# Products for the softmax maxima on 64 rows of TensorE, two heads at a time on its two row halves

## The chip, the cores and the metric

The kernel runs on one core of one Trainium2 chip. The metric is the device time of one execution in microseconds; a run's time is read beside the times of the kernel before. The engines are TensorE (PE; its weight loads are PEld), VectorE (DVE), ScalarE (ACT), GpSimd (POOL) and SyncE (SP), which issues the transfers. TensorE multiplies by a stationary operand of up to 128 rows by 128 columns, which a weight load (LDWEIGHTS) puts into its array, and streams the moving operand through.

## The reference, cut to what matters

One step of a trunk of two layers over 128 context tokens and 512 latent tokens. The layer that the change touches is the odd one, whose middle is windowed attention with 16 query heads in 4 groups (one KV head each), head size 64, a window of 128 latent tokens, 256 cached tokens and one sink per head:

```
def banded_attend(q, k, v, ck, cv, scale, sink):
    ...
    s_loc = jnp.where(allowed, einsum('bhgnqd,bhnkd->bhgnqk', qb, kb) * scale, NEG)
    s_ctx = einsum('bhgnqd,bhkd->bhgnqk', qb, ck) * scale
    s_sink = broadcast(sink)
    p = jax.nn.softmax(jnp.concatenate([s_ctx, s_loc, s_sink], -1), axis=-1)
```

The context tokens attend to the 128 context keys alone, with the same sink.

## The kernel before

The whole program is one stream per engine, ordered by plans that are written out by hand; the engines wait for each other by semaphores. The two feed-forward parts of each layer, with weights split into a high and a low half (`w_hi`, `w_lo`, three products each, L2189 and L2218), take most of the time. The attention of the odd layer is the stage `pe_swa`, `act_swa`, `dve_swa`, between the input projection (`pe_odd_in`) and the output projection.

Its operands are kept in two halves as well, a rounded one (fp32r) and the rest. `q_two` has for each head 128 rows: the 64 rounded rows and the 64 rows of the rest. The rounded rows of an even head lie in rows 0 to 63 and those of an odd head in rows 64 to 127, the rest in the other 64. `k_hi` holds the rounded keys twice, in rows 0 to 63 and again in 64 to 127; `k_lo` likewise the rest. One product over 128 rows so gives (rounded + rest of the query) times rounded key.

The work is cut into groups. A group is one KV head (4 query heads) and one tile of 128 queries: 4 KV heads by 4 latent tiles n = 0 to 3 and, beside n = 0, the context tile (n = -1): 20 groups in 16 steps. A latent tile sees 2 (n = 0 and 3) or 3 local key blocks and 2 cached ones, the context tile 1 block: 76 blocks. For each group, in this order:

- four *units*, one per head i (`pe_unit`, `dve_unit`): the scores of 128 queries against all their keys, laid queries by keys, only for the row's maximum. On TensorE: the local keys (L931, 256 or 384 columns), the window's masks, added as products of `ident_b` and `causal_b` in bf16 (L933 for the left edge, L936 for the right; 128 columns each), and the 256 cached keys (L937); for the context tile one product of 128 columns (L927). Unit u uses PSUM banks 0 and 1 or 2 and 3, by turns, and waits until VectorE has read unit u - 2 (`unit_read`). VectorE reduces each unit to a maximum (L1099) and after the fourth forms the negated maximum against the sink and a diagonal of it (L1103, L1106, L679; `fresh_max`).
- for each key block, `scores` (keys by queries for all four heads: the diagonal L985, `k_hi` L987, `k_lo` L988, at an edge a mask L990), an exponential on ScalarE (L1081), and `values` (L999: four float32 products of 65 columns, each of which the hardware does in two, so 8 loads and 8 matmuls).
- the division (L1174 to L1177), a flip of the result (L1006), and its two halves `hx_hi` (ScalarE, L1089) and `hx_lo` (VectorE, L1183).

`swa_plan` gives one order for all engines. The units of the next step are drawn ahead into the present one: with four units to come, two go behind the second block's values or scores and two behind the third's; a step of n = 3 has eight to come (the next KV head's n = 0 and its context tile) and sets four and four. The first eight units of the plan (`SWA_FIRST`) are done in `pe_odd_in`, ahead of the projection's last 48 products.

Elsewhere in the program, 64-row products stand in one place, L1336 in the mLSTM stage: groups of products on one half of the rows and then on the other, between 128-row products (L615 before, the transposes L1324 behind).

Of the kernel before, what the change touches and what calls it, by code (L numbers as in the profile page):

```python
# [22 lines left out]
P = 128  # L23
# [5 lines left out]
PAST = 256  # L29
# [95 lines left out]
def swa_plan():  # L125

    steps = swa_groups()
    units = [[("unit", g, i) for g in step for i in range(4)] for step in steps] + [[]]
    rows, late = [], {0: {1: ("turn", 8), 3: ("turn", 9)}, 1: {0: ("halve", 8), 2: ("halve", 9)}}
    for t, step in enumerate(steps):  # L130
        own = [(g, j) for g in step for j in range(len(g["blocks"]))]
        per = -(-len(units[t + 1]) // (len(own) - 2))
        for i, block in enumerate(own):
            rows.append((block, units[t + 1][(i - 1) * per:i * per] if i else [], late.get(t, {}).get(i)))
    plan, before, turning, low = list(units[0]), None, [], []
    start = len(plan)
    for block, ahead, extra in rows + [(None, [], None)] * 3:
        plan += [("low", g, 0) for g in low]
        low = []
        if block:  # L140
            plan.append(("scores",) + block)
        ending = []
        if before:
            plan.append(("values",) + before)
            if before[1] == len(before[0]["blocks"]) - 1:
                ending = [before[0]]
        plan += ahead
        if extra:
            plan.append((extra[0], None, extra[1]))
        for g in turning:  # L150
            plan.append(("flip", g, 0))
            low.append(g)
        turning, before = ending, block
    return plan, start


def build(nc, io, upto=6):

    with ExitStack() as ctx:
# [754 lines left out]

            return (512 - P, 512) if g["n"] < 0 else (512 - g["local"], 512 + PAST)

        def pe_unit(pe, g, i):

            u, h = 4 * g["g"] + i, g["h"]
            if i == 0:  # L920
                pe.wait_ge(k_ready, 4)
                pe.wait_ge(q_ready, 2 * h + 2)
            if u >= 2:
                pe.wait_ge(unit_read, u - 1)
            bank, query = 2 * (u % 2), q_two[:, 4 * h + i, g["q0"]:g["q0"] + P]
            if g["n"] < 0:
                nc.tensor.matmul(ps[:, bank, 512 - P:512], query, k_hi[:, h, 0:CTX], start=True,  # L927
                                 stop=True).then_inc(unit_done, 1)
                return
            a, k0 = 512 - g["local"], g["k0"]  # L930
            nc.tensor.matmul(ps[:, bank, a:512], query, k_hi[:, h, k0:k0 + g["local"]], start=True, stop=False)  # L931
            if g["lo"] < g["n"]:
                nc.tensor.matmul(ps[:, bank, a:a + P], ident_b[:], causal_b[:, 0, 0, :], start=False,  # L933
                                 stop=g["hi"] == g["n"] + 1)
            if g["hi"] > g["n"] + 1:
                nc.tensor.matmul(ps[:, bank, 512 - P:512], ident_b[:], causal_b[:, 1, 0, :], start=False, stop=True)  # L936
            nc.tensor.matmul(ps[:, bank + 1, 0:PAST], query, k_hi[:, h, T:], start=True, stop=True).then_inc(unit_done, 1)  # L937

        def pe_odd_in(pe, chunk, product):

            for q in range(2):
                pe.wait_ge(lo_done, chunk + 2 + q + 1)
                for c in ((0, 1, 2, 3, 4), (4, 0, 1, 2, 3))[q]:
                    if q == 0 and c == 4:
                        pe.wait_ge(odd_out, 2)
                    rows, width = slice(c * P, (c + 1) * P), KV_HEADS * HEAD
                    for t in range(KT // 2):
                        cols = slice(t * width, (t + 1) * width)
                        for a, w in ((hx_hi, w_hi), (hx_hi, w_lo), (hx_lo, w_hi)):
                            first = q == 0 and t == 0 and a is hx_hi and w is w_hi  # L950
                            last = nc.tensor.matmul(ps[:, v_bank(c), 0:width], a[:, 4 * q + t, rows], w[:, q, cols],
                                                    start=first, stop=q == 1 and t == 3 and a is hx_lo)
                    if q == 1 and c != 3:
                        last.then_inc(v_done, 1)
                last.then_inc(w_used, 1)
            for b in range(2, 6):
                for q in range(2):
                    pe.wait_ge(lo_done, chunk + 2 * b + q + 1)
                    if q == 0 and b < 4:
                        pe.wait_ge(v_filled, 1 if b == 2 else CHUNKS)  # L960
                    elif q == 0:
                        pe.wait_ge(odd_out, 2 * (b - 2))
                    product(4 * (b % 2) + 2 * q, q, hx_hi, hx_lo, 0, 8, True, True)
                    if b == 5 and q == 0:
                        pe.wait_ge(odd_out, 8)
                        for _, g, i in SWA_PLAN[0:SWA_FIRST]:
                            pe_unit(pe, g, i)
            pe.wait_ge(odd_out, 10)

        def pe_swa(pe):  # L970

            for kind, g, x in SWA_PLAN[SWA_FIRST:]:
                if kind == "unit":
                    pe_unit(pe, g, x)
                elif kind == "scores":
                    b, h = g["b"] + x, g["h"]
                    kcol, _, side = g["blocks"][x]
                    if x == 0:
                        pe.wait_ge(fresh_max, g["g"] + 1)
                    if b >= 2:  # L980
                        pe.wait_ge(w_p_ready, b - 1)
                    out = ps[:, 4 + b % 2, :]
                    by_head = out.rearrange("p (i q) -> p i q", q=P)
                    queries = q_two[:, 4 * h:4 * h + 4, g["q0"]:g["q0"] + P]
                    nc.tensor.matmul(out, ones_r[:], diag_o[:, g["g"] % 4].rearrange("p i q -> p (i q)"),  # L985
                                     start=True, stop=False)
                    nc.tensor.matmul(by_head, k_hi[:, h, kcol:kcol + P], queries, start=False, stop=False)  # L987
                    ins = nc.tensor.matmul(by_head, k_lo[:, h, kcol:kcol + P], queries, start=False, stop=side is None)  # L988
                    if side is not None:
                        ins = nc.tensor.matmul(out, ident_b[:], causal_b[:, side].rearrange("p i q -> p (i q)"),  # L990
                                               start=False, stop=True)
                    ins.then_inc(w_st_ready, 1)
                elif kind == "values":
                    b, last = g["b"] + x, x == len(g["blocks"]) - 1
                    pe.wait_ge(w_p_ready, b + 1)
                    if x == 0 and g["g"] >= 2:
                        pe.wait_ge(w_done, g["g"] - 1)
                    for i in range(4):
                        ins = nc.tensor.matmul(ps[:, 6 + g["g"] % 2, i * (HEAD + 1):(i + 1) * (HEAD + 1)],  # L999
                                               prob_o[:, b % 4, i * P:(i + 1) * P], v_aug[:, g["blocks"][x][1], g["h"], :],  # L1000
                                               start=(x == 0 and i == 0), stop=last and i == 3)
                    ins.then_inc(w_pv_done, 1)
                elif kind == "flip":
                    pe.wait_ge(w_scaled, g["g"] + 1)
                    for pair in range(2):
                        ins = nc.tensor.transpose(ps[:, 6 + g["g"] % 2, pair * P:(pair + 1) * P],  # L1006
                                                  o_tok[:, g["g"] % 2, 2 * pair:2 * pair + 2, :].rearrange("p i d -> p (i d)"),
                                                  ident[:])
                    ins.then_inc(w_flipped, 1)
# [120 lines left out]
        def dve_odd_in(dve, chunk):  # L1130
# [16 lines left out]
            for b in range(2, 6):  # L1147
# [8 lines left out]
                if b == 5:  # L1156
                    for _, g, i in SWA_PLAN[0:SWA_FIRST]:
                        dve_unit(dve, g, i)
                if b > 2:
                    dve_low_query(dve, n)  # L1160
                    dve_low_query(dve, n + 1)
                split_lo(dve, chunk + 2 * b + 3, 1, 8)

        def dve_swa(dve):

            for kind, g, x in SWA_PLAN[SWA_FIRST:]:
                if kind == "unit":
                    dve_unit(dve, g, x)
                elif kind == "values" and x == len(g["blocks"]) - 1:
                    par = g["g"] % 2  # L1170
                    sums = ps[:, 6 + par, 0:4 * (HEAD + 1)].rearrange("p (i d) -> p i d", d=HEAD + 1)
# [1325 lines left out]
```

## Time and profile before

| what | us |
|---|---|
| median of 3 runs | 2759.65 |
| lowest and highest run | 2758.34, 2760.72 |
| span of the profiled execution | 2755.2 |
| TensorE busy in it | 2631.6 |
| VectorE busy | 1495.7 |
| ScalarE busy | 1044.2 |

The profiled execution has its own time, the span from its first instruction to its last; the device time of the runs holds what lies around the span as well, and their median is 4.45 us above it. The rows further down are from this execution. A matmul's row gives its start and a duration that includes its way through the array, so that the durations of neighbours overlap; what a product costs in a stream is the distance from its start to that of the next. Where several like instructions follow each other they stand in one row, with x and their number.

### The profile page before, as it was taken

The numbers are of one execution on the slowest core, as the hardware profiler recorded it, in microseconds if no ns is written. First come the engines' busy times: TensorE is split into PE (matmuls) and PEld (weight loads), VectorE is DVE, ScalarE is ACT, GpSimd is POOL, SyncE is SP. The second block draws the span as 40 slices with busy tenths as digits, with TensorE's granted clock in tenths as the row PEclk, the third lists the DMA queues.
The fourth block names the chain that finished last, engine by engine and source line by source line (L and its number), as shares of the span: only waits on it lengthen the run. The fifth ranks groups of instructions, "written<-read, shape, count | busy, mean of one in ns | idle before, by whom it ended". The sixth has DMA issues, their size and how long they took to land.

```text
span 2755.2 us, 41342 instructions
## 1 busy us (share of the span) xinstructions
PE 2631.6 (96%) x16891; PEld 2493.4 (90%) x16915; DVE 1495.7 (54%) x2411; ACT 1044.2 (38%) x1590; POOL 3.7 (0%) x5
## 2 busy tenths in 40 slices
PE   6999999999987999999999999999989989999998
PEld 6999999896557899999998999998978879999998
DVE  6888434634556477743467774346555446322334
ACT  4333334444553452223455222345333255222332
POOL 0000000000000000000000000000000000000000
PEclk7999999999999999999999999999989999999999
DMA  6666234321000165523446552343310024322344
GB/s 242 211 201 207 83 126 148 131 77 32 1 24 16 54 208 183 190 88 116 148 138 212 180 181 85 124 148 123 95 40 1 1 62 130 100 76 71 111 149 136
DMA packets 87770, 320.17 MB, mean 116 GB/s; under 512 B 12487, under 2 KB 16599, under 8 KB 87127
## 3 DMA queue, kind: packets, MB, share of 16 engines
q1 hardware_dynamic: 87638, 318.37, 35.7%
q8 instruction: 88, 1.44, 0.2%
q14 instruction: 44, 0.35, 0.0%
HBM read 312.44 MB, written 3.23 MB: 115 GB/s over the span
## 4 chain that ended last, share of the span: by engine, by line
PE 85%; DVE 7%; ACT 3%; issue 2%; DMA 1%; SPq 1%; another core or an unknown queue 0%; DVEq 0%; ACTq 0%
PE ps L2189 43%; PE ps L2218 29%; PE ps L999 2%; PE ps L755 2%; DVE w_lo L417 1%; PE ps L608 1%; ACT w_hi L411 1%; DMA w_raw<-in_ffn_gu 1%; PE ps L2252 1%; PE ps L985 1%; DVE hx_lo L1986 1%; DVE xsq L1977 1%; PE ps L556 1%; PE ps L988 1%; PE ps L987 1%
## 5 line engine op out<-in xcount | busy, mean ns | idle before, releaser
L417 DVE TENSOR_TENSOR w_lo<-w_raw,w_hi 128x1024 fp32r<-128x1024 f32 (+1 forms) x384 | 521.1, 1358 | 902.6 <-ACT w_hi L411 901.5
L411 ACT CAST w_hi<-w_raw 128x1024 fp32r<-128x1024 f32 (+1 forms) x384 | 444.0, 1157 | 1208.6 <-PE ps L2189 714.1
L2189 PE MATMUL ps<-hx_hi,w_hi 128*128 128x320 f32 x2688 | 613.7, 309 | 11.7 <-DVE hx_lo L1536 5.7
L2189 PE MATMUL ps<-hx_hi,w_lo 128*128 128x320 f32 x2688 | 612.5, 308 | 0.0
L2189 PE MATMUL ps<-hx_lo,w_hi 128*128 128x320 f32 x2688 | 612.2, 308 | 0.0
L2189 PEld LDWEIGHTS ps<-hx_hi,w_hi 128*128 128x128 f32 x2688 | 451.0, 188 | 13.0 <-issue 7.5
L2189 PEld LDWEIGHTS ps<-hx_lo,w_hi 128*128 128x128 f32 x2688 | 450.8, 188 | 0.0
L2189 PEld LDWEIGHTS ps<-hx_hi,w_lo 128*128 128x128 f32 x2688 | 450.8, 188 | 0.0
L2218 PE MATMUL ps<-hh_hi,w_hi 128*128 128x320 f32 x1408 | 435.1, 309 | 3.0 <-DVE hh_lo L2081 3.0
L2218 PE MATMUL ps<-hh_hi,w_lo 128*128 128x320 f32 x1408 | 433.0, 308 | 0.0
L2218 PE MATMUL ps<-hh_lo,w_hi 128*128 128x320 f32 x1408 | 433.0, 308 | 0.0
L2218 PEld LDWEIGHTS ps<-hh_hi,w_hi 128*128 128x128 f32 x1408 | 263.8, 187 | 4.7 <-issue 4.0
L2218 PEld LDWEIGHTS ps<-hh_lo,w_hi 128*128 128x128 f32 x1408 | 263.8, 187 | 0.6
L2218 PEld LDWEIGHTS ps<-hh_hi,w_lo 128*128 128x128 f32 x1408 | 263.8, 187 | 0.0
L2218 PE MATMUL ps<-hx_hi,w_hi 128*128 128x320 f32 x672 | 220.5, 328 | 23.3 <-DVE hx_lo L1986 14.5
L2218 PE MATMUL ps<-hx_lo,w_hi 128*128 128x320 f32 x672 | 212.0, 315 | 0.0
L2218 PE MATMUL ps<-hx_hi,w_lo 128*128 128x320 f32 x672 | 211.8, 315 | 0.0
L2218 PEld LDWEIGHTS ps<-hx_hi,w_hi 128*128 128x128 f32 x672 | 129.8, 193 | 39.5 <-DVE hx_lo L1986 13.7
L2218 PEld LDWEIGHTS ps<-hx_lo,w_hi 128*128 128x128 f32 x672 | 130.9, 195 | 0.5
L2218 PEld LDWEIGHTS ps<-hx_hi,w_lo 128*128 128x128 f32 x672 | 130.6, 194 | 0.0
L1914 DVE SCALAR_TENSOR_TENSOR ada_junk<-ring_a,cond_b 128x1024 f32<-128x1024 f32 x96 | 117.1, 1220 | 3.7 <-DVE ring_a L1914 0.5
L1914 DVE SCALAR_TENSOR_TENSOR ring_a<-ring_a,cond_b 128x1024 f32<-128x1024 f32 x96 | 117.1, 1220 | 0.0
(300 smaller groups left out, 2626.0 us busy)
## 6 DMA issues: line engine op xcount, KB each, us to landing
w_raw<-in_ffn_gu SPq DMA_DIRECT2D x212, 512.0 KB, 3.6
w_raw<-in_ffn_dn SPq DMA_DIRECT2D x128, 704.0 KB, 4.1
ring_a<-in_ada_w SPq DMA_DIRECT2D x96, 512.0 KB, 4.5
ada_top<-in_ada_w SPq DMA_DIRECT2D x32, 512.0 KB, 4.6
w_raw<-in_even_in SPq DMA_DIRECT2D x16, 512.0 KB, 3.6
w_raw<-in_odd_in SPq DMA_DIRECT2D x12, 512.0 KB, 4.5
first_a<-in_ada_w SPq DMA_DIRECT2D x8, 512.0 KB, 11.9
w_raw<-in_even_out SPq DMA_DIRECT2D x8, 512.0 KB, 3.6
```

Source lines behind the costliest of these rows:

```text
L411: nc.scalar.copy(w_hi[:, slot, 0:tiles * P], w_raw[:, slot, 0:tiles * P]).then_inc(hi_done, 1)
L417: nc.vector.tensor_tensor(w_lo[:, slot, 0:tiles * P], w_raw[:, slot, 0:tiles * P], w_hi[:, slot, 0:tiles * P], ALU.subtract).then_inc(lo_d ...
L556: ins = nc.tensor.matmul(ps[:, bank + n, 0:b - a], w_qb[:, k, tile * P:(tile + 1) * P], pa[:, k, a:b], start=(k == 0), stop=(k == 1))
L608: nc.tensor.matmul(ps[:, 6 + two, :], value_ones(x, h), prob_e[:, b % 3, :], start=(x == 0), stop=(x == 5)).then_inc(e_pv, 1)
L755: last = nc.tensor.matmul(ps[:, tok_bank(which, c), :], a[:, 2 * i + k, c * P:(c + 1) * P], w[:, q, cols], start=i == 0 and k == 0 and a i ...
L985: nc.tensor.matmul(out, ones_r[:], diag_o[:, g["g"] % 4].rearrange("p i q -> p (i q)"), start=True, stop=False)
L987: nc.tensor.matmul(by_head, k_hi[:, h, kcol:kcol + P], queries, start=False, stop=False)
L988: ins = nc.tensor.matmul(by_head, k_lo[:, h, kcol:kcol + P], queries, start=False, stop=side is None)
L999: ins = nc.tensor.matmul(ps[:, 6 + g["g"] % 2, i * (HEAD + 1):(i + 1) * (HEAD + 1)], prob_o[:, b % 4, i * P:(i + 1) * P], v_aug[:, g["bloc ...
L1914: ins = nc.vector.scalar_tensor_tensor(out=product, in0=tile, scalar=1.0, in1=cond_b[:, ci, :], op0=ALU.mult, op1=ALU.mult, accum_out=mods ...
L2189: last = nc.tensor.matmul(ps[:, out_bank + h, 0:TH], w, a[:, k, h * TH:(h + 1) * TH], start=(start and w is wh and a is hi), stop=(stop an ...
L2218: last = nc.tensor.matmul(ps[:, bank, 0:TH], w, a[:, k0 + t, half(h)], start=first and t == 0 and w is wh and a is hi, stop=last_chunk and ...
```

## The change

The products for the maxima contract the 64 rounded rows of the query and the key alone, so the rest of the query no longer enters the maximum. Two heads (i and i + 1) form a pair: the even head's products use rows 0 to 63 and the odd head's rows 64 to 127. In a pair the two local products come first, then the two cached ones, then the masks of the first head and of the second; the masks stay products over 128 rows. Each head's last product raises `unit_done`. A pair waits for `unit_read` to reach u, the number of all units before it, instead of u - 1 for each unit. The plan has pairs in place of units, and VectorE does its two reductions in a row, as it did.

```
-    units = [[("unit", g, i) for g in step for i in range(4)] for step in steps] + [[]]
+    pairs = [[("units", g, i) for g in step for i in (0, 2)] for step in steps] + [[]]
...
-        per = -(-len(units[t + 1]) // (len(own) - 2))
+        at = [1 + j * (len(own) - 2) // max(len(pairs[t + 1]), 1) for j in range(len(pairs[t + 1]))]
...
-        def pe_unit(pe, g, i):
+        def pe_units(pe, g, i):
...
+            tiles = []
+            for e in range(2):
+                rows = slice(64 * e, 64 * e + 64)
+                tiles.append((2 * e, q_two[rows, 4 * h + i + e, g["q0"]:g["q0"] + P], k_hi[rows, h, :]))
             if u >= 2:
-                pe.wait_ge(unit_read, u - 1)
-            bank, query = 2 * (u % 2), q_two[:, 4 * h + i, g["q0"]:g["q0"] + P]
+                pe.wait_ge(unit_read, u)
             if g["n"] < 0:
...
+                for bank, query, keys in tiles:
+                    nc.tensor.matmul(ps[:, bank, 512 - P:512], query, keys[:, 0:CTX], start=True,
+                                     stop=True).then_inc(unit_done, 1)
                 return
             a, k0 = 512 - g["local"], g["k0"]
...
+            for bank, query, keys in tiles:
+                nc.tensor.matmul(ps[:, bank, a:512], query, keys[:, k0:k0 + g["local"]], start=True, stop=False)
+            for bank, query, keys in tiles:
+                nc.tensor.matmul(ps[:, bank + 1, 0:PAST], query, keys[:, T:], start=True, stop=True)
+            for bank, query, keys in tiles:
+                if g["lo"] < g["n"]:
+                    ins = nc.tensor.matmul(ps[:, bank, a:a + P], ident_b[:], causal_b[:, 0, 0, :], start=False,
+                                           stop=g["hi"] == g["n"] + 1)
+                if g["hi"] > g["n"] + 1:
+                    ins = nc.tensor.matmul(ps[:, bank, 512 - P:512], ident_b[:], causal_b[:, 1, 0, :], start=False, stop=True)
+                ins.then_inc(unit_done, 1)
...
                 if kind == "units":
                     dve_unit(dve, g, x)
+                    dve_unit(dve, g, x + 1)
```

## Rows read from the trace of the kernel before

**Rows 1.** The page: span, and busy time of the engines.

```profile
span 2755.2 us, 41342 instructions
...
PE 2631.6 (96%) x16891; PEld 2493.4 (90%) x16915; DVE 1495.7 (54%) x2411; ACT 1044.2 (38%) x1590; POOL 3.7 (0%) x5
```

**Rows 2.** Timeline of PE and PEld: start, us, engine, line; a 384-column spaced pair.

```profile
2070.34 0.19 PEld L931 LDWEIGHTS ps<-k_hi,q_two 128*128 128x128 f32 x1
...
2070.64 0.23 PE L933 MATMUL ps<-causal_b,ident_b 128*128 128x128 bf16 x1
2070.70 0.22 PE L936 MATMUL ps<-causal_b,ident_b 128*128 128x128 bf16 x1
...
2071.41 0.38 PE L1006 MATMUL ps<-ident,o_tok 128*128 128x128 f32 x2
...
2073.13 0.42 PE L931 MATMUL ps<-k_hi,q_two 128*128 128x384 f32 x1
```

**Rows 3.** Timeline of PE, a 256-column spaced pair and what follows.

```profile
2094.78 0.36 PE L931 MATMUL ps<-k_hi,q_two 128*128 128x256 f32 x1
...
2095.59 0.40 PE L985 MATMUL ps<-diag_o,ones_r 128*128 128x512 f32 x1
```

**Rows 4.** Timeline of DVE, the reductions of the pair of rows 2.

```profile
2071.13 1.56 DVE L1099 TENSOR_REDUCE maxes<-ps 128x1 f32<-128x640 f32 x2 [1.51 <-PE ps L937]
```

**Rows 5.** Timeline of PE and PEld around L1336 in the mLSTM stage.

```profile
801.99 0.28 PE L615 MATMUL ps<-prob_e,v_six 128*128 128x128 f32 x1
...
802.19 0.18 PEld L1336 LDWEIGHTS ps<-mqk 64*128 64x128 f32 x1
...
802.74 0.30 PEld L1336 LDWEIGHTS ps<-mqk 64*128 64x128 f32 x4
...
803.30 0.75 PEld L1336 LDWEIGHTS ps<-mqk 64*128 64x128 f32 x6
...
805.69 0.27 PE L1336 MATMUL ps<-mqk 64*128 64x128 f32 x1
...
805.89 0.14 PEld L1324 LDWEIGHTS ps<-ident,mqk 128*128 128x128 f32 x1
```

**Rows 6.** Timeline of PE and PEld at a boundary; in brackets idle time before, and its releaser.

```profile
2102.06 0.19 PEld L931 LDWEIGHTS ps<-k_hi,q_two 128*128 128x128 f32 x1
...
2103.48 0.39 PE L931 MATMUL ps<-k_hi,q_two 128*128 128x256 f32 x1 [0.42 <-DVE maxes L1099]
...
2104.55 0.38 PE L1006 MATMUL ps<-ident,o_tok 128*128 128x128 f32 x2
...
2107.38 0.45 PE L985 MATMUL ps<-diag_o,ones_r 128*128 128x512 f32 x1
```

**Rows 7.** Timeline of DVE at the same boundary.

```profile
2102.73 2.71 DVE L1099 TENSOR_REDUCE maxes<-ps 128x1 f32<-128x512 f32 x4 [1.17 <-PE ps L937]
...
2106.35 0.42 DVE L1183 TENSOR_TENSOR hx_lo<-ps,hx_hi 128x256 fp32r<-128x256 f32 x1
2106.68 0.48 DVE L1099 TENSOR_REDUCE maxes<-ps 128x1 f32<-128x128 f32 x2
```

**Rows 8.** Windows: stretch, busy us of each engine, granted clock PEclk, DMA share, GB/s.

```profile
2004.00:2014.20 10.20, 8.13 (x29) 7.30 (x30) 8.96 (x19) 0.00 (x0) 0.00 (x0) 0.50 0.10 26
2038.20:2041.60 3.40, 3.40 (x14) 2.57 (x14) 2.07 (x3) 0.37 (x1) 0.00 (x0) 0.50 0.00 0
884.00:892.00 8.00, 5.00 (x34) 4.50 (x33) 3.65 (x4) 4.25 (x8) 0.00 (x0) 1.00 0.17 41
```

**Rows 9.** Timeline of PE, DVE and PEld at the start.

```profile
2005.01 0.58 PE L931 MATMUL ps<-k_hi,q_two 128*128 128x256 f32 x1 [4.34 <-DVE maxes L1099]
...
2006.09 1.36 DVE L1099 TENSOR_REDUCE maxes<-ps 128x1 f32<-128x512 f32 x2 [0.53 <-PE ps L937]
...
2009.08 0.33 PEld L2189 LDWEIGHTS ps<-hx_hi,w_hi 128*128 128x128 f32 x1
```

**Rows 10.** Timeline of PE, after the eight units' groups have started.

```profile
2037.05 0.41 PE L999 MATMUL ps<-v_aug,prob_o 128*128 128x65 f32 x2 [1.84 <-DVE hx_lo L1183]
```

More of the change, by code:

```diff
@@ L131, in swa_plan @@
         own = [(g, j) for g in step for j in range(len(g["blocks"]))]
-        per = -(-len(units[t + 1]) // (len(own) - 2))
+        at = [1 + j * (len(own) - 2) // max(len(pairs[t + 1]), 1) for j in range(len(pairs[t + 1]))]
         for i, block in enumerate(own):
-            rows.append((block, units[t + 1][(i - 1) * per:i * per] if i else [], late.get(t, {}).get(i)))
-    plan, before, turning, low = list(units[0]), None, [], []
+            rows.append((block, [pair for j, pair in zip(at, pairs[t + 1]) if j == i], late.get(t, {}).get(i)))
+    plan, before, turning, low = list(pairs[0]), None, [], []
     start = len(plan)
@@ L922, in pe_unit @@
                 pe.wait_ge(q_ready, 2 * h + 2)
+            tiles = []
+            for e in range(2):
+                rows = slice(64 * e, 64 * e + 64)
+                tiles.append((2 * e, q_two[rows, 4 * h + i + e, g["q0"]:g["q0"] + P], k_hi[rows, h, :]))
             if u >= 2:
-                pe.wait_ge(unit_read, u - 1)
-            bank, query = 2 * (u % 2), q_two[:, 4 * h + i, g["q0"]:g["q0"] + P]
+                pe.wait_ge(unit_read, u)
             if g["n"] < 0:
-                nc.tensor.matmul(ps[:, bank, 512 - P:512], query, k_hi[:, h, 0:CTX], start=True,
-                                 stop=True).then_inc(unit_done, 1)
+                for bank, query, keys in tiles:
+                    nc.tensor.matmul(ps[:, bank, 512 - P:512], query, keys[:, 0:CTX], start=True,
+                                     stop=True).then_inc(unit_done, 1)
                 return
             a, k0 = 512 - g["local"], g["k0"]
[L931 to L937, printed above, removed]
+            for bank, query, keys in tiles:
[9 more added lines that the diff above has]
+                ins.then_inc(unit_done, 1)
         def pe_odd_in(pe, chunk, product):
@@ L966, in pe_odd_in @@
                         for _, g, i in SWA_PLAN[0:SWA_FIRST]:
-                            pe_unit(pe, g, i)
+                            pe_units(pe, g, i)
             pe.wait_ge(odd_out, 10)
@@ L972, in pe_swa @@
             for kind, g, x in SWA_PLAN[SWA_FIRST:]:
-                if kind == "unit":
-                    pe_unit(pe, g, x)
+                if kind == "units":
+                    pe_units(pe, g, x)
                 elif kind == "scores":
@@ L1158, in dve_odd_in @@
                         dve_unit(dve, g, i)
+                        dve_unit(dve, g, i + 1)
                 if b > 2:
@@ L1166, in dve_swa @@
             for kind, g, x in SWA_PLAN[SWA_FIRST:]:
-                if kind == "unit":
+                if kind == "units":
                     dve_unit(dve, g, x)
+                    dve_unit(dve, g, x + 1)
                 elif kind == "values" and x == len(g["blocks"]) - 1:
```

## The prediction

> **What bounds the kernel now.** I read the page first: TensorE is busy 96% of 2755.2 us [rows 1]. The attention of the odd layer lies at 2020 to 2192 us, with its first eight products for maxima drawn forward to 1999.6 to 2009.1. So I read the timeline there, one engine at a time, and then the waits. Nearly all through 2037 to 2192 TensorE goes from one product to the next, and ScalarE and VectorE wait for it. It is TensorE's order that sets the end, and anything that lengthens or shortens a step of it moves the whole kernel.
>
> A unit is one head's products for a maximum. Units come in three settings:
> - *Spaced pairs*: two units, then a flip of an older group, one score block and one values block, then the group's other two units. There are 24 such pairs (tiles n = 1, 2, 3 of four KV heads, two pairs each): 16 with 384 local columns and two masks a head (n = 1, 2), 8 with 256 and one mask (n = 3).
> - *Boundaries*: three times, when the next KV head begins, four units of n = 0 stand back to back, and shortly after four context units (128 columns).
> - *The start*: eight units of groups 0 and 1 inside the input projection, in which TensorE pauses 4.34 us [rows 9].
>
> A spaced pair of 384 columns now costs, from the load at 2070.34 to the flip's first product at 2071.41, 1.07 us [rows 2]; one of 256 costs 0.84 (first load 0.03 before 2094.78, to 2095.59) [rows 3]. Its reductions end at 2071.13 + 1.56 = 2072.69 and the next pair starts at 2073.13 [rows 2, 4]: 0.44 us of slack.
>
> **The change, part by part.** The order of the work on each engine is unchanged: written out for all 16 steps, the new plan has each pair where its two units stood. No DMA, no ScalarE and no VectorE instruction is added or removed, and the number of matmuls is the same. What changes is (a) 64 rows instead of 128, the two heads on different halves, (b) the order inside a pair: both local, both cached, then the masks, which are still 128-row products, and (c) the wait: a pair waits until *both* reductions of the pair before it are done, where unit u waited only for unit u - 2.
>
> *Price of the halves.* The trace has 64-row products in one place, L1336. Where the work passes from one half to the other, loads go two by two: four loads in 0.30 us, where later, all on one half, six take 0.75, a pitch of 0.11 [rows 5]. Four at that pitch would take 0.52. So loads and products of the two halves do run side by side, and I take one head's time for both.
>
> *Price of the switch.* Going from 128 rows to 64 the next load starts 0.20 us after the last 128-column product (801.99 to 802.19), and going back the same (805.69 to 805.89) [rows 5]. 128 columns pass in 0.06 (L933 to L936, [rows 2]), so about 0.14 us goes by with the array empty, and the load behind it (0.11) is covered by nothing. Each pair has two switches. The Trainium skill, page TensorEngine Tiling (Array Packing), section Tiling Modes, says that changing the tiling mode drains TensorE; these rows agree, and give 0.14 us for it, which the page does not.
>
> *A spaced pair after*, to the next product's first column, with 0.06 us per 128 columns (0.17 for 384, 0.11 for 256): switch 0.14, load 0.11, local 0.17, cached 0.11, switch 0.14, mask load 0.04, four masks 0.24, and 0.05 of the next load that a short mask does not cover (the last product was 256 columns long before). Sum 1.00 against 1.07. With 256 columns and two masks: 0.14 + 0.11 + 0.11 + 0.11 + 0.14 + 0.04 + 0.12 + 0.05 = 0.82 against 0.84. Gain 16 x 0.07 + 8 x 0.02 = 1.3 us. The bounds: with no switch cost (2 x 0.14) each pair gains 0.28 more, 6.7 us in all; with the halves one after another it loses 0.28 (384) or 0.22 (256) more, 6.2 us in all.
>
> The Trainium skill, page TensorE: Matmul & The Clock Gate, section on packing small matmuls, measures 3.07 times for four row tiles, that is 77% of the ideal. As an estimate, two halves at 77% would make local plus cached 0.08 us longer than my side-by-side figure, 2 us over 24 pairs. I keep the rows' figure.
>
> *The wait at spaced pairs.* The first head's count now goes up after its last mask: 0.14 + 0.11 + 0.17 + 0.11 + 0.14 + 0.04 + 0.06 = 0.77 to the start of that mask, 0.23 for it, 0.04 to VectorE: 1.04 after the pair's start, where now it is 0.79 (2070.34 to 2071.13). Two reductions (1.56) end at 2.60; the next pair comes at about 2.70. No stall, and 0.1 us to spare. Behind them the diagonal is ready at 3.6, the first score block that needs it starts no earlier than 1.00 + 2 x 1.58 = 4.2. It stays covered.
>
> *The wait at a boundary.* Here it costs. Count from the first load, 2102.06. Now: first reduction at +0.67, four in a row without a break (2.71) to +3.38; TensorE takes units 3 and 4 as their banks come free and reaches the flip at 2104.55, its load 0.1 earlier at +2.39; low half at +4.29, reductions of the first two context units at +4.62; the score block L985 at 2107.38, load +5.26 [rows 6, 7]. After: first pair's head 1 is seen at 0.14 + 0.11 + 0.11 + 0.11 + 0.14 + 0.04 + 0.23 + 0.04 = +0.92. Two reductions of 0.65 to 0.70: +2.27. Only now may pair 2 start (+2.30). Its array is already empty: 0.11 + 0.11 + 0.11 + 0.14 + 0.04 + 0.23 + 0.04 = 0.78, VectorE has stood idle since +2.27 and goes on at +3.07; two more end at +4.42. TensorE leaves at +2.96, 0.57 later than now. VectorE is 1.04 later; negation, diagonal and low half (2105.43 to 2106.68, 1.25) put the reductions of the first context pair at +5.7, and the second context pair waits for both of them (0.48): +6.2. It needs 0.11 + 0.06, and the switch 0.14, so the load of L985 is at about +6.5 instead of +5.26. That is 1.25 us lost, three times: +3.75 us. Nothing after it gives it back, since TensorE is what all wait for.
>
> *The start.* The clock is at half there (granted 0.50 from 2004.0 to 2014.2, [rows 8]), so TensorE's pieces double. Now unit 2 starts at 2005.01 after one reduction, and the third reduction at 2006.09; after, pair 2 starts after two, at 2005.6, with 3 x 0.21 + 0.2 + 0.05 + 0.33 = 1.2 to its first head: the third reduction at 2006.85. Then the same pattern as at a boundary: group 1's first pair waits for reductions up to 2008.2, VectorE ends its diagonal at 2009.1, two reductions to 2009.6, second context pair, switch, and the projection's load at about 2010.2 instead of 2009.08 [rows 9]. +1.1 us, on TensorE's path, since the projection's last 48 products follow.
>
> *2025 to 2037.* VectorE works almost without a break up to the wait of 1.84 us that TensorE has at 2037.05 [rows 10]; its first reduction there comes 0.25 later. +0.25.
>
> Sum: 3.75 + 1.1 + 0.25 - 1.3 = +3.8 us. Span 2755.2 + 3.8 = 2759.0. The shown runs have a median of 2759.65, 4.45 above this span; the same distance gives 2763.45, and I say **2763.5 us**, 0.14% more. About 0.2% (5.5 us) is what a measurement of this kernel can tell from no change, so this is within it, on the slow side.
>
> **Rivals.**
> 1. *Side by side, but the switch costs nothing* (what I read as a drain belongs to the place at L1336). Then 24 pairs gain 6.7 more, and the three boundaries and the start get some 0.84 and 0.5 back (two switches before a reduction and one behind the context pair): 3.8 - 6.7 - 2.5 - 0.5 = -5.9, 2753.7 us, faster by 0.21%. For it: L1336 is one place. Against it: both directions show the same 0.20. Chance 0.12.
> 2. *The clock falls at the boundaries* (the other side). TensorE's pauses there grow from 0.42 [rows 6] to about 1.4, and a second one of about 1.1 us follows. The stretch at half level from 2038.2 to 2041.6 is full of work [rows 8]: half of its 3.4 us, 1.7, is lost, and I take as much for each fall. One fall gives 2765.2, three 2768.6; from two falls on it is measurably slower. For it: the level was at half, 1.2 GHz, soon after the pause before 2037.05 (1.84, [rows 8, 10]). Against: pauses of 1.40 and 1.60 at 884 to 892 us left it at 1.00 [rows 8]. Chance 0.18 for two or more.
> 3. *The halves run one after another* (fp32r may differ from L1336's two-pass float32): +6.2, 2769.7 us. Chance 0.08.
> 4. *The wait is hidden*: reductions start earlier than I add up, and the boundaries and the start cost nothing. Then -1.3, 2758.4 us. Against: VectorE's four reductions are back to back now [rows 7], and the new wait must break them. Chance 0.12.
>
> **How the numbers follow.** Forecast 0.50, rivals 0.12, 0.18, 0.08, 0.12. Slower by over 0.2%: 0.18 + 0.08 + 0.05 from the forecast's upper edge = 0.31. Faster: rival 1 lies just past the edge of -5.5, so of its 0.12 a part falls inside: 0.10 with the forecast's lower edge. Same: 0.59. Range: 2755.5 to 2770. It takes in rivals 2, 3 and 4 and the errors of the switch price of up to 0.15 us a pair or so on the low side, and leaves out rival 1 (0.12) and what lies above rival 3.
>
> **What would show each step.** 64-row loads in pairs a few ns apart and a spaced 384 pair of 1.00 us from the last L999 to the next product: halves and switch right. 1.3 or 0.7 instead would be rival 3 or 1. TensorE idle some 1.4 us ahead of the second pair at a boundary, released by the reduction, and VectorE idle 0.8 us ahead of the third reduction: the wait right. L985 behind the context units 6.5 us after the boundary's first load. Granted clock under 1.00 between 2102 and 2112: rival 2. What would make it wrong most easily: the price of the switch, paid 80 times and read from two places; an error of 0.1 us in it moves the sum by 5 us.

## The result, and the profile after

The changed kernel takes **2767.28 us** (median of 13 runs, 2761.43 to 2770.35); the kernel before, run beside it, 2758.08 (13 runs, 2754.85 to 2763.60). The ratio is **1.003, with a 95% interval of 1.0023 to 1.0037**: 9.2 us slower, all of the interval above 0.2%. That lies inside the range 2755.5 to 2770, but outside the class that I had called likeliest, within 0.2%. Its profiled execution spans 8.4 us more than that of [rows 1].

The page of the changed kernel, and from the view of the cores the granted clock. Nothing but the span has moved: the engines have the same instructions and, within 4 us, the same busy time.

```profile
span 2763.6 us, 41342 instructions
...
PE 2633.2 (95%) x16891; PEld 2489.4 (90%) x16915; DVE 1495.8 (54%) x2411; ACT 1043.6 (38%) x1590; POOL 3.7 (0%) x5
```

```profile
core 0: 2763.6 us, clock 0.976
```

The kernel before has 0.979 in that place.

A spaced pair, timeline of PE and PEld, which answers to [rows 2]:

```profile
2088.67 0.44 PE L936 MATMUL ps<-k_hi,q_two 64*128 64x384 f32 x2
2088.95 0.28 PE L938 MATMUL ps<-k_hi,q_two 64*128 64x256 f32 x2
2089.16 0.23 PE L941 MATMUL ps<-causal_b,ident_b 128*128 128x128 bf16 x1
...
2089.39 0.39 PE L1014 MATMUL ps<-ident,o_tok 128*128 128x128 f32 x2
...
2088.67 0.19 PEld L936 LDWEIGHTS ps<-k_hi,q_two 64*128 64x128 f32 x2
```

The two 64-row loads begin 3 ns apart, and 0.19 us is the time of both. From the last values product's start (2088.47) to the flip's first product it is 0.93 us; before, it was 1.12. The pair is shorter, by more than I had said.

The second boundary, timelines of PE and then DVE, which answer to [rows 6, 7]:

```profile
2108.74 0.39 PE L936 MATMUL ps<-k_hi,q_two 64*128 64x256 f32 x2
...
2109.18 0.29 PE L944 MATMUL ps<-causal_b,ident_b 128*128 128x128 bf16 x2
2110.79 0.39 PE L936 MATMUL ps<-k_hi,q_two 64*128 64x256 f32 x2 [1.33 <-DVE maxes L1107]
...
2111.35 0.39 PE L1014 MATMUL ps<-ident,o_tok 128*128 128x128 f32 x2
...
2114.57 0.33 PE L931 MATMUL ps<-k_hi,q_two 64*128 64x128 f32 x2 [1.03 <-DVE maxes L1107]
2114.82 0.50 PE L993 MATMUL ps<-diag_o,ones_r 128*128 128x512 f32 x1
```

```profile
2109.45 1.29 DVE L1107 TENSOR_REDUCE maxes<-ps 128x1 f32<-128x512 f32 x2 [1.35 <-PE ps L944]
2111.49 1.29 DVE L1107 TENSOR_REDUCE maxes<-ps 128x1 f32<-128x512 f32 x2 [0.76 <-PE ps L944]
...
2113.70 0.42 DVE L1193 TENSOR_TENSOR hx_lo<-ps,hx_hi 128x256 fp32r<-128x256 f32 x1
2114.03 0.48 DVE L1107 TENSOR_REDUCE maxes<-ps 128x1 f32<-128x128 f32 x2
```

Where the four reductions of [rows 7] ran 2.71 us without a break, they now come two by two with 0.76 idle between; TensorE waits 1.33 for the first two and, ahead of the second context pair, 1.03 more. All this is the wait as foretold.

What was not in the sum is in the view of windows, which has the granted clock in the seventh place. First the changed kernel, then the kernel before over the first stretch:

```profile
2062.50:2079.50 17.00, 16.17 (x64) 13.69 (x64) 6.84 (x19) 3.23 (x7) 0.00 (x0) 0.50 0.00 1
2158.10:2164.90 6.80, 6.55 (x26) 5.80 (x26) 1.21 (x4) 1.73 (x4) 0.00 (x0) 0.50 0.00 0
...
2079.60:2086.00 6.40, 6.33 (x49) 5.54 (x49) 3.30 (x9) 2.37 (x5) 0.00 (x0) 1.00 0.00 0
```

```profile
2062.50:2079.50 17.00, 16.53 (x117) 14.66 (x119) 10.11 (x29) 5.81 (x13) 0.00 (x0) 1.00 0.00 1
```

At 1.2 GHz, half level, TensorE is busy 16.17 of the 17 us and gets 64 products done, where before it did 117 at 2.4 GHz. The timeline shows what it did as the level fell: first the second pair of the first boundary after its wait, then the score block already at the slow pitch (512 columns in 0.43 us; from 2058.24 it was 0.23).

```profile
2061.68 0.39 PE L936 MATMUL ps<-k_hi,q_two 64*128 64x256 f32 x2 [1.32 <-DVE maxes L1107]
...
2062.24 0.39 PE L1014 MATMUL ps<-ident,o_tok 128*128 128x128 f32 x2
2062.38 0.67 PE L993 MATMUL ps<-diag_o,ones_r 128*128 128x512 f32 x1
2062.84 0.63 PE L995 MATMUL ps<-q_two,k_hi 128*128 128x512 f32 x1
2063.27 0.63 PE L996 MATMUL ps<-q_two,k_lo 128*128 128x512 f32 x1
2063.70 1.80 PE L1007 MATMUL ps<-v_aug,prob_o 128*128 128x65 f32 x8
```

**The books of the profiled execution.** I compared the start of each of the 76 score blocks in the two traces. From the block behind the second boundary's context pairs (2114.82) to its like behind the third (2156.95), where the clock stays at 1.00 in both, it is 42.13 us after and 41.98 before: the boundary costs 0.94 and the six spaced pairs give back 0.79. Three boundaries are +2.8, four heads of pairs -3.1, the start +0.6: about +0.4 us. The stretches at 0.50 add up to 134.5 us of the span after and 116.3 before; half of the difference is **9.1 us** lost to the clock. 0.4 + 9.1 = 9.5, against 8.4 of span.

Half of a stretch can be too much, as the block starts show: the head with the stretch of 17.1 us fell behind by 7.15 us, 0.15 of it direct, so the clock took 7.0 and not 8.5. In that stretch the pause ahead of the second context pair is 0.58 us where it is 1.03 at full level. The 6.8 us at 2158.1 took 3.2. The kernel before lost some 1.7 us in a stretch of 3.4 at 2021.1, where the changed kernel was at full level. That makes the clock's part about 8.5 us; with the direct 0.4 it is close to the 8.7 us by which this stage grew.

One profile could be a chance. But each execution has its mean granted clock on record: 0.9757 over the 20 of the changed kernel, 0.9787 over the 53 of the kernel before that ran beside the experiments. That is 17 us more at half level, some 8 us lost.

### The profile page after: what moved, and what is told of

Read it like the earlier page. It is cut to its first block, busy times and chain, and to the rows that moved or that the text cites. A ratio compares the mean times of both kernels' runs of the same rounds, so it can differ in the third digit from the quotient of the medians.

```text
span 2763.6 us, 41342 instructions
## 1 busy us (share of the span) xinstructions
PE 2633.2 (95%) x16891; PEld 2489.4 (90%) x16915; DVE 1495.8 (54%) x2411; ACT 1043.6 (38%) x1590; POOL 3.7 (0%) x5
## 4 chain that ended last, share of the span: by engine, by line
PE 85%; DVE 8%; ACT 3%; issue 2%; DMA 1%; SPq 1%; another core or an unknown queue 0%; DVEq 0%; ACTq 0%
PE ps L2199 43%; PE ps L2228 28%; PE ps L1007 2%; PE ps L755 2%; DVE w_lo L417 1%; PE ps L608 1%; ACT w_hi L411 1%; DMA w_raw<-in_ffn_gu 1%; PE ps L993 1%; PE ps L2262 1%; DVE hx_lo L1996 1%; DVE xsq L1987 1%; PE ps L996 1%; PE ps L995 1%; PE ps L556 1%
```

## Experiments

Two theories on the fall of the clock. **W**: the new pauses at the boundaries (1.33 and 1.03 us) do it, whatever the rows. **H**: the 64-row work (half of the array, and the switches around it) does it, whatever the pauses. Each kernel ran beside the kernel before on the same chip; "here" is that kernel's median.

### Same order and wait, 128 rows

```
-                rows = slice(64 * e, 64 * e + 64)
-                tiles.append((2 * e, q_two[rows, 4 * h + i + e, g["q0"]:g["q0"] + P], k_hi[rows, h, :]))
+                tiles.append((2 * e, q_two[:, 4 * h + i + e, g["q0"]:g["q0"] + P], k_hi[:, h, :]))
```

> The changed kernel's order and wait, with the old operands of 128 rows (the full query in the maximum, as before the change). Theory W (the wait for both reductions makes TensorE pause at the three boundaries and at the start, and the pauses bring the clock down): the pauses of about 1.3 and 1.0 us stay, stretches at half clock begin at boundaries as in the changed kernel, ratio 1.001 to 1.004. Theory H (the 64-row products bring the clock down, since half of the array idles, or the mode switches do): no stretch at half clock at the boundaries, ratio at most 1.001. Both: no mode switch, and a spaced pair of 384 columns at 0.11 + 2 x 0.17 + 2 x 0.11 + 0.24 + 0.05 = 0.96 us against 1.07 before the change and 0.93 after it.

Measured: 2758.54 us (11 runs), before here 2757.53, ratio 1.0005 (0.9996 to 1.0014). Timeline of PE at its first boundary, and windows of the first two:

```profile
2064.45 0.50 PE L935 MATMUL ps<-k_hi,q_two 128*128 128x256 f32 x2 [1.33 <-DVE maxes L1106]
...
2068.36 0.44 PE L930 MATMUL ps<-k_hi,q_two 128*128 128x128 f32 x2 [1.07 <-DVE maxes L1106]
```

```profile
2063.00:2070.00 7.00, 4.61 (x35) 4.05 (x33) 5.44 (x15) 1.40 (x3) 0.00 (x0) 1.00 0.01 2
2105.00:2112.00 7.00, 4.62 (x34) 3.94 (x33) 4.99 (x15) 0.97 (x2) 0.00 (x0) 1.00 0.01 2
```

The pauses are the same to 0.04 us, and the clock stays at 1.00 through both; only 3.4 us from 2149.6 are at 0.5. So W alone falls: pauses without 64-row pairs cost one short stretch, and nothing that the medians show. It also splits the gain of the spaced pairs. Per head they give 0.60 us here and 0.79 in the changed kernel, so most of it is the order, with the masks last, and 0.19 per head is the halves. Timelines of PE, the kernel before and then this one:

```profile
2070.73 0.37 PE L937 MATMUL ps<-k_hi,q_two 128*128 128x256 f32 x1
2070.93 0.34 PE L931 MATMUL ps<-k_hi,q_two 128*128 128x384 f32 x1
```

```profile
2074.02 0.40 PE L937 MATMUL ps<-k_hi,q_two 128*128 128x256 f32 x2
2074.26 0.23 PE L940 MATMUL ps<-causal_b,ident_b 128*128 128x128 bf16 x1
```

A cached product cost 0.20 us behind a short mask; two of them behind the long local products cost 0.24 together.

### The wait taken away: a bank for each unit

```
+        def unit_small(n):
+            return n in (-1, 0, LAT // P - 1)
...
+            if unit_small(g["n"]):
+                return i, 0, 512
...
+            free = max(unit_free(g, i), unit_free(g, i + 1))
+            if free:
+                pe.wait_ge(unit_read, free)
```

Groups whose unit has up to 512 columns put it in one PSUM bank instead of two, local and cached side by side, so four units have a bank each, and a pair waits only for the last reduction that read its own banks. It was run three ways: on the changed kernel (pairs_four_banks), with 128 rows (pairs_128_four_banks), and on the kernel before with its single units (units_four_banks).

> The changed kernel, with each unit of a group of 512 columns or fewer (n = 0, n = 3, context) in one PSUM bank of its own, so that four units of such a group need not wait for each other. Theory W: the pauses of 1.3 us between the two pairs of a boundary vanish, no stretch at half clock begins there, the gain at the spaced pairs (3.1 us) is left: ratio 0.997 to 0.999, faster than the kernel before the change. Theory H: the 64-row products are all there, so the falls of the clock stay: ratio 1.001 to 1.003.

> The kernel before the change with the same four banks for the groups of 512 columns or fewer, 128 rows, unit by unit. Both theories: its own pauses at the boundaries (0.42, 0.16 and about 0.3 us) and at the start vanish, some 3 us: ratio 0.998 to 0.9995. The difference between this one and the pairs in four banks is what the 64-row pairs are worth without their wait: W says 2 us in favour of the pairs, H says the pairs are 3 us or more slower.

> The pairs in four banks, with the old 128 rows: the pairs' order (masks last) without the row halves and without mode switches. It separates what the order gives from what the 64 rows give. If the gain of the pairs over the units in four banks (3.2 us) is mostly the order: 1 us slower than the 64-row pairs in four banks, ratio to the kernel before 0.9965 or so, from 0.10 us a pair read in the 128-row pairs against 0.14 in the 64-row ones. If the halves give it: as the units in four banks less nothing, 3 us slower than the 64-row pairs.

Measured: pairs, 64 rows 2745.62 us (5 runs), ratio 0.996 (0.9947 to 0.9974); pairs, 128 rows 2745.78 (5 runs), 0.9958 (0.9944 to 0.9971); single units 2748.84 (6 runs), 0.9966 (0.9954 to 0.9978). All three beat both kernels, and by more than expected (0.997 to 0.999 for the pairs, 0.998 to 0.9995 for single units). None has a stretch at half level at its boundaries, and their mean clocks are 0.9804, 0.9804 and 0.9810. The boundary of the first, timelines of PE and DVE, and its windows:

```profile
2098.29 0.28 PE L963 MATMUL ps<-causal_b,ident_b 128*128 128x128 bf16 x2
...
2100.27 0.50 PE L949 MATMUL ps<-k_hi,q_two 64*128 64x128 f32 x4
2100.70 0.50 PE L1012 MATMUL ps<-diag_o,ones_r 128*128 128x512 f32 x1
```

```profile
2097.91 2.48 DVE L1126 TENSOR_REDUCE maxes<-ps 128x1 f32<-128x512 f32 x4 [1.35 <-PE ps L963]
```

```profile
2055.00:2062.00 7.00, 7.00 (x54) 6.01 (x54) 4.31 (x11) 2.26 (x5) 0.00 (x0) 1.00 0.00 0
2097.00:2104.00 7.00, 7.00 (x55) 6.04 (x55) 5.46 (x15) 2.33 (x6) 0.00 (x0) 1.00 0.00 0
```

No line at the boundary has a bracket on PE, four reductions run without a break, and head to head it is 39.56 us against 42.13 (39.73 with 128 rows, 40.41 with single units, 41.98 in the kernel before). So 64-row pairs without pauses keep the clock: H alone falls too, at least for pairs. And 64 rows against 128 are worth 0.2 us in the medians, inside the spread of either.

### The pauses filled, the wait kept

```
+            if busy is not None and i == 2 and g["n"] in (0, -1):
+                pe.wait_ge(w_p_ready, busy - 1)
+                for _ in range(5 if g["n"] == 0 else 4):
+                    nc.tensor.matmul(ps[:, 4 + busy % 2, :], k_hi[:, h, 0:P], k_hi[:, h, 0:512], start=True, stop=True)
```

Products that nothing uses, 512 columns each, stand in the pause ahead of each second pair. In pairs_filled_64 they are on rows 0 to 63 alone (`k_hi[0:64, ...]` twice).

> The changed kernel with idle work in the pauses: before the second pair of each boundary five products of 512 columns, and before the second context pair four, into the bank of the next score block, which overwrites them. They fill 1.15 and 0.9 us of pauses of 1.3 and 1.0 us. Theory W: the pauses' own cost stays (about 1 us a boundary), but the clock no longer falls there: ratio 1.0000 to 1.0015. If the pauses cost by their length alone and the clock has another cause (theory H): stretches at half clock stay, ratio 1.003 or more.

> The filled pauses again, but the idle work uses 64 rows of the array on one half. If any stream of products keeps the clock up: as with 128-row filling, ratio 1.0000 to 1.001, no stretch at half clock at the boundaries. If products on 64 rows count for less than products on 128: stretches at half clock return, ratio 1.002 to 1.003.

Measured: 128-row filling 2757.67 us (11 runs), 1.0001 (0.9992 to 1.001); 64-row filling 2756.43 (11 runs), 0.9999 (0.999 to 1.0008). Neither has a fall at the boundaries. Window and PE timeline of the first, then a window of the second:

```profile
2063.00:2070.00 7.00, 6.89 (x44) 5.22 (x43) 5.35 (x15) 1.27 (x3) 0.00 (x0) 1.00 0.01 2
```

```profile
2063.14 1.41 PE L930 MATMUL ps<-k_hi 128*128 128x512 f32 x5
2064.65 0.39 PE L940 MATMUL ps<-k_hi,q_two 64*128 64x256 f32 x2
```

```profile
2059.00:2066.00 7.00, 6.95 (x44) 5.07 (x44) 4.79 (x13) 1.06 (x3) 0.00 (x0) 1.00 0.01 2
```

The second pair starts as late as in the changed kernel (head to head 42.12 and 42.10 us, changed kernel 42.13), so these runs take nothing of the wait away, only the emptiness of TensorE during it. Yet of the 9.2 us lost, +0.1 and -1.2 are left: some 9 and 10 us come back, and the mean clocks are 0.9788 and 0.9793, as in the kernel before. This is the cleanest sign that the loss is the clock's. Filling with 64 rows does as well as with 128, so half the rows, in work as dense as this, did not bring the clock down.

### The changed kernel again

> The changed kernel once more, for a second profile. If the pauses at the boundaries bring the clock down nearly always: at least one stretch at half clock begins at a boundary again, ratio 1.003. If the stretch of 17 us was a rare event: none or one short one, and the ratio 1.001 to 1.002.

Measured, beside the last but one and with no edit: 2766.77 us (7 runs), before here 2757.60, ratio 1.0031 (1.002 to 1.0042). The loss repeats, with a mean clock of 0.9761; its place does not. The first boundary now costs 3.4 us at half level, and the long stretch begins right behind the second boundary's second context pair:

```profile
2110.20:2134.00 23.80, 23.80 (x98) 20.34 (x96) 6.75 (x17) 4.83 (x11) 0.00 (x0) 0.50 0.00 0
```

### 64-row units one at a time

```
-            bank, query = 2 * (u % 2), q_two[:, 4 * h + i, g["q0"]:g["q0"] + P]
+            rows = slice(64 * (i % 2), 64 * (i % 2) + 64)
+            bank, query, keys = 2 * (u % 2), q_two[rows, 4 * h + i, g["q0"]:g["q0"] + P], k_hi[rows, h, :]
```

The kernel before, with its order and its wait (unit u for u - 2), but 64 rows in each unit. A unit's local and cached products stand on either side of its 128-row masks, so two units have six switches where a pair has two.

> The kernel before the change with 64-row units, one at a time in the old order and with the old wait: no two heads side by side, four mode switches where a pair has two, pauses as before the change. Each 384-column unit then costs 0.15 + 0.11 + 0.17 + 0.11 + 0.10 + 0.12 = 0.76 against 0.5 now: +0.2 to +0.3 us a unit, 48 units in spaced pairs and the rest at boundaries, 10 to 16 us in all. Theory W: no stretch at half clock at the boundaries, ratio 1.004 to 1.006. Theory H: 64-row products and switches bring the clock down by themselves: stretches at half clock, ratio 1.008 or more.

Measured: 2801.80 us (4 runs), ratio 1.0153 (1.013 to 1.0177), mean clock 0.9695 against 0.9788. Two windows, and from the timeline of PE the longest of the five waits for a reduction between 2037 and 2192:

```profile
2070.10:2104.20 34.10, 33.72 (x123) 26.93 (x121) 10.75 (x30) 6.66 (x15) 0.00 (x0) 0.50 0.00 0
2131.50:2162.20 30.70, 30.32 (x110) 24.10 (x109) 9.45 (x26) 5.59 (x13) 0.00 (x0) 0.50 0.00 0
```

```profile
2073.42 0.67 PE L928 MATMUL ps<-k_hi,q_two 64*128 64x128 f32 x2 [0.38 <-DVE maxes L1100]
```

Contrary to what I had written, the switches are six and not four, and two heads do meet here: the cached product of one and the local product of the next lie on different halves and start together.

```profile
2066.97 0.38 PE L938 MATMUL ps<-k_hi,q_two 64*128 64x256 f32 x1
2066.97 0.38 PE L932 MATMUL ps<-k_hi,q_two 64*128 64x256 f32 x1
```

Both long stretches begin right behind the four units of a boundary (2066.50 to 2069.5 and 2127.79 to 2130.8), where this work is densest, and in neither boundary is a wait over 0.4 us. So 64-row work can bring the clock down without pauses of a microsecond, if there is enough of it with its switches. The two mean clocks give 2 x 0.0093 x 2800 = 52 us more at half level, 26 us of the 44 lost.

### Is it the switches?

```
+            nc.tensor.matmul(ps[:, 0, 512 - P:512 - P + 16], q_two[0:64, 4 * h + i, g["q0"]:g["q0"] + P], k_hi[0:64, h, 0:16], start=True, stop=True)
```

The 128-row pairs, with one 64-row product of 16 columns ahead of each: two switches per pair as in the changed kernel, but full rows in the pair itself. Beside it ran pairs_128_rows once more.

> The 128-row pairs with one small extra product in front of each pair (64 rows, 16 columns, overwritten by the pair's own first product), so that each pair has the two mode switches of the changed kernel while its real products keep 128 rows. Direct price 0.15 + 0.11 + 0.10 = 0.36 us a pair, of which at the boundaries a part falls into the wait: 9 to 13 us in all, 1.004 to 1.005. If the switches (the array empty twice a pair) are what brings the clock down together with the pauses: stretches at half clock at the boundaries, as in the changed kernel, and 8 us more: 1.007 or above. If the half-empty array of the 64-row products is: no such stretches, 1.004 to 1.005.

> The 128-row pairs with the changed kernel's pauses once more, for a second profile. If pauses and 64-row pairs are both needed for the long stretches at half clock: none longer than 3.4 us at the boundaries again, ratio 1.000 to 1.001. If the first profile was lucky: a stretch of over 6 us, ratio over 1.002.

Measured: 2775.86 us (4 runs) with switches, ratio 1.0063 (1.0046 to 1.0079); 2757.58 (10 runs) without, 1.000 (0.9991 to 1.001). Timeline and a window of the first:

```profile
2087.46 0.27 PE L928 MATMUL ps<-k_hi,q_two 64*128 64x16 f32 x1
2087.67 0.62 PE L936 MATMUL ps<-k_hi,q_two 128*128 128x384 f32 x2
```

```profile
2076.20:2086.40 10.20, 9.96 (x39) 8.78 (x39) 2.33 (x7) 1.70 (x5) 0.00 (x0) 0.50 0.00 0
```

Of the 18.3 us between them most is the extra products and switches themselves: a head without a fall is 45.27 us long against 42.45. By the four heads and the start I put this direct part at 11 to 15 us, which leaves 3 to 7 for the clock; the two mean clocks, 0.9768 and 0.9801, would make it 9. The ratio falls between the two that I had set. The profiled execution has stretches of 10.2, 3.4 and 3.4 us at half level at its boundaries; pairs_128_again has one of 3.4. The switches take a part in it, then, but four runs, a direct part of this size and two estimates so far apart do not say whether they are all of it.

### Do the halves run side by side?

```
-                rows = slice(64 * e, 64 * e + 64)
+                rows = slice(0, 64)
```

> The changed kernel with both heads of a pair on rows 0 to 63, so that they can't run side by side. For the odd head these rows hold the rest of the query instead of the rounded part, so its maximum is another one; only the time is meant. If the halves run side by side in the changed kernel: the two loads and streams now follow each other, and a spaced 384 pair from the last values product to the next product grows by 0.17 + 0.11 = 0.28 us, a 256 pair by 0.22. If they did not: no difference.

Measured: 2774.11 us (2 runs), ratio 1.0059 (1.0038 to 1.0079); mean clock 0.9755, as the changed kernel has.

```profile
2083.23 0.61 PE L936 MATMUL ps<-k_hi,q_two 64*128 64x384 f32 x2
...
2084.01 0.23 PE L941 MATMUL ps<-causal_b,ident_b 128*128 128x128 bf16 x1
```

From local product to mask it is 0.78 us, in the changed kernel 0.49: 0.29 more a pair. The kernel loses 15.6 us to the kernel before beside it, 6.4 more than the changed kernel does, though from two runs only. That is rival 3, and it shows that in the change the halves do overlap.

### The runs together

Difference from the kernel before on the same chip, in us:

```
                              64-row pairs      128-row pairs
pauses at the boundaries      +9.2, +9.2        +1.0, -1.0
pauses filled (64-row pairs)  +0.1, -1.2        (not run)
no pauses (four banks)        -11.9             -11.8
```

Only one corner has the loss. Among these kernels it takes both pauses and 64-row pairs. The mean granted clocks say the same: 0.9755 and 0.9761 in that corner, 0.9788 to 0.9804 in the others, 0.9782 to 0.9789 in the kernel before. Outside the table, pairs_128_switch and units_64_rows lose clock too, the one with pauses and switches but full rows in its pairs, the other with many switches and hardly a pause.

## Why the prediction was right, and where it was wrong

The time is in the range, the direction of the sum was right, and each wait came where it was put. The size and the class were wrong, and the step that failed is the one called *The clock falls at the boundaries*: I kept the clock out of the sum and gave it 0.18.

**The clock (rival 2).** I priced a fall at 1.7 us, half of a stretch of 3.4, by the one row of a stretch full of work [rows 8], and three of them at 2768.6 in all. What came at the boundaries was of another size: stretches of 17.1 and 6.8 us in one profile, of 3.4 and 23.9 in the other, and none in the one profile of the kernel before. The stretch of 17.1 us took 7.0, and the one of 23.9 took 10.9 (a head of 53.03 us against 42.13). The argument against it, two pauses of 1.40 and 1.60 that left the clock at 1.00 [rows 8], held for 128-row work: pairs_128_rows has just such pauses, and one short fall in each of its two profiles. It did not carry over to pauses that have 64-row pairs on both sides. The total of rival 2, 2768.6, is close to the 2767.28 measured, but that is luck: it has three small falls where there were a long and a short one, on a direct sum that was 3.4 too high. The Trainium skill, page TensorE: Matmul & The Clock Gate, section on HAM oscillation, counts half of the time at half level as lost. This case's traces agree roughly: 18.2 us more at half level would be 9.1 lost, and the block starts show about 8.5.

**The wait at a boundary: right.** From the last values product (2108.59; I had counted from the load, which in the kernel before comes 0.05 later) I had the first reduction at +0.92, the second pair at +2.30, the third reduction at +3.07, the context reductions at +5.7 and the second context pair at +6.2. They came at +0.86, +2.20, +2.90, +5.44 and +5.98. The pause was 1.33 (said: some 1.4), VectorE's 0.76 (0.8). The cost is 0.94 each, not 1.25, so 2.8 us stand for the term of 3.75: the price of going back to 128 rows, too high as the next point shows, stands in the chain several times.

**The spaced pairs: right in sign, mis-sized.** I said a gain of 0.07 and 0.02, 1.3 us in all; it was 0.14 and 0.10 on the mean, 3.1 in all. Two terms were off. Back to 128 rows costs 0.10 (cached product's start 2088.95, its 0.11, mask load 2089.16), not 0.14 and 0.04 for the load, since the bf16 load is hardly seen; in the other direction 0.15 came as taken: the load starts 0.20 behind the last values product, before the change 0.05. Part of these 0.15 seems to be the values product's own load, as the values stand 0.11 apart, a load's pitch; behind a mask, in pairs_four_banks, the 64-row load comes 0.15 after the mask's start, 0.06 of it the mask's columns, and the switch costs 0.09. And the 0.05 of the load behind the masks costs nothing at once, but 0.08 to 0.11 comes back inside the score block that follows each second pair. Both delays agree with a drained array, which the Trainium skill names for a change of mode on page TensorEngine Tiling (Array Packing), section Key Properties. Rival 1, a free switch, is out.

**The start:** +0.6, not +1.1. The pattern was right (TensorE stands 1.37 and 0.83 us, the level is half), only less of it is on the path:

```profile
2009.36 0.47 PE L931 MATMUL ps<-k_hi,q_two 64*128 64x128 f32 x2 [1.37 <-DVE maxes L1107]
2010.66 0.48 PE L931 MATMUL ps<-k_hi,q_two 64*128 64x128 f32 x2 [0.83 <-DVE maxes L1107]
```

**Rivals 3 and 4** are out: pairs_one_half shows what serial halves would be, and the wait is not hidden.

So the direct terms come to +0.4 us where I had +3.8, and without the clock the change would have been within 0.2%: the filled kernels are just that, +0.1 and -1.2 us. That the forecast of 2763.5 is only 3.8 us off is partly luck as well. The change cost 9.2 us and not 3.8, the direct part 3.4 less than the sum had, with the clock on top, and the kernel before, run again, came out 1.6 us below the 2759.65 that I had added to. The 4.45 us between its median and its profiled span was no fixed distance either: every execution with both on record has 1.8 to 2.1, which makes the profiled execution of the kernel before a quick one.

**What stays open.** Why pauses and 64-row pairs together bring the level down, and keep it down through full work: half of the rows idle, or the array empty at each switch. The 64-row filling, dense and harmless, and the 16-column product, sparse and costly, both point to the switches; neither is decisive. A pair that leaves the half-row setting without an empty array was not tried.

## What to carry to other kernels

Before products are paired, look at what the pairing does to the wait: one wait for both reductions turned a gap of 0.42 us into pauses of 1.33 and 1.03, and a bank for each unit was worth 9 us on the kernel before and, with the pairs' order, 12, where the halves themselves gave under 1. Where such a change leaves TensorE with new pauses, do not price the clock by one short stretch: here that was 3.4 us, and 17.1 and 23.9 came. Test it by filling the pause with products that nobody reads: if the time comes back with every start where it was, it was the clock.

## What the hardware showed unexpectedly

- The clock stayed at half level for 17.1 and 23.9 us while TensorE was busy in 95% and all of it; with 64-row units one at a time, for 34.1 and 30.7 us. Pauses of the same length around 128-row pairs gave 3.4 us or nothing.
- The stretches fall at different places in two executions of the same kernel (2062.5 in one, 2110.2 in the other), yet the medians of 13 and 7 runs agree to 0.5 us.
- 64-row loads and products on the two halves start 3 ns apart and take together the time of one; going into this setting costs 0.15 us behind a values product and 0.09 behind a mask, and leaving it 0.10.
